# Expert weight tiles moved in pairs in a PEER layer: 2 MB transfers of 16 KB a partition, in three and two pairs of buffers

## The diff under test

Two U tiles, and two V tiles, are loaded by one transfer of 2 MB. `expert_u` is laid out on the host so that a partition's part of both tiles is one piece of 16 KB (`u_pairs`); the rows of `expert_v` already lie so. The buffers are used as three pairs (U) and two pairs (V). A pair's load waits until both of its buffers were read; before, each single load waited for one. The first pair of V is issued one U tile later than the first V tile was, and the second pair after the last U tile.

```diff
-        v_rows = io["expert_v"].rearrange("(g p r) d -> g r p d", p=P, r=2)
+        v_pairs = io["expert_v"].rearrange("(g p r) d -> g p r d", p=P, r=2)
...
+                def load_u(g):
+                    s = g % (RU // 2)
+                    sp.dma_start(ut[:, 2 * s:2 * s + 2, :], io["u_pairs"][g].rearrange("p r k n -> p r (k n)")).then_inc(ut_in[s], 16)
...
                 def load_v(e):
+                    s = (e + 2) % RV
                     if e < RV:
-                        sp.wait_ge(e_done, NE + (-6, -5, -2, -1)[e] + 1 + 4)
+                        sp.wait_ge(e_done, NE + (-5, -1)[e // 2] + 1 + 4)
                     else:
-                        sp.wait_ge(vl_out, e - RV + 1)
-                    sp.dma_start(ut[:, (e + 2) % RV, :], v_rows[e // 2, e % 2]).then_inc(v_in[e % RV], 16)
+                        sp.wait_ge(vl_out, e - RV + 2)
+                    sp.dma_start(ut[:, s:s + 2, :], v_pairs[e // 2]).then_inc(v_in[e // 2 % 2], 16)
...
-                    for e in range(max(8 * lo, RU), 8 * hi):
+                    for e in range(max(8 * lo, RU), 8 * hi, 2):
...
-                        sp.wait_ge(e_done, e - RU + 1 + 4)
-                        sp.dma_start(ut[:, e % RU, :], io["u_tiles"][e].rearrange("p k n -> p (k n)")).then_inc(ut_in[e % RU], 16)
+                        sp.wait_ge(e_done, e - RU + 2 + 4)
+                        load_u(e // 2)
...
                 for e in range(4, NE):
-                    load_v(e)
+                    if e % 2 == 0:
+                        load_v(e)
                     if e % 2 == 1 and e // 2 + 1 < NG:
                         gate_tiles(e // 2 + 1)
...
                 def v_hi(e):
-                    act.wait_ge(v_in[e % RV], 16 * (e // RV) + 16)
+                    if e % 2 == 0:
+                        act.wait_ge(v_in[e // 2 % 2], 16 * (e // RV) + 16)
...
-        "u_tiles": a["expert_u"][0].reshape(P // 2, P, 2, KT, P).transpose(0, 2, 4, 3, 1).reshape(P, P, KT, P),
+        "u_pairs": a["expert_u"][0].reshape(P // 2, P, 2, KT, P).transpose(0, 4, 2, 3, 1),
```

More of the change, by code:

```diff
@@ L1986, in peer @@
         xT_in = [tl.sem(f"i_xT_in{k}") for k in range(4)]
-        ut_in = [tl.sem(f"i_ut_in{k}") for k in range(RU)]
+        ut_in = [tl.sem(f"i_ut_in{k}") for k in range(RU // 2)]
         e_done = tl.sem("i_e_done")
@@ L2006, in peer @@
         gl_out = tl.sem("i_gl_out")
-        v_in = [tl.sem(f"i_v_in{k}") for k in range(RV)]
+        v_in = [tl.sem(f"i_v_in{k}") for k in range(RV // 2)]
         vh_out = tl.sem("i_vh_out")
@@ L2035, in _ @@
                     sp.dma_start(sk[:, ks, :], io["keysT"][:, ks, :]).then_inc(q_first[half], 16)
-                for e in range(2):
-                    sp.dma_start(ut[:, e, :], io["u_tiles"][e].rearrange("p k n -> p (k n)")).then_inc(ut_in[e], 16)
-                    if e == 0:
+                def load_u(g):
+                    s = g % (RU // 2)
+                    sp.dma_start(ut[:, 2 * s:2 * s + 2, :], io["u_pairs"][g].rearrange("p r k n -> p r (k n)")).then_inc(ut_in[s], 16)
+                for g in range(1):
+                    load_u(g)
+                    if g == 0:
                         for q in range(4):
@@ L2044, in _ @@
                 sp.dma_start(x1[:, 0, :], dr["x1"][0:P, :]).then_inc(x1_in[0], 16)
-                for e in range(2, RU):
-                    sp.dma_start(ut[:, e, :], io["u_tiles"][e].rearrange("p k n -> p (k n)")).then_inc(ut_in[e], 16)
+                for g in range(1, RU // 2):
+                    load_u(g)
                 def keys(p):
@@ L2092, in _ @@
                 load_v(0)
-                load_v(1)
                 sp.wait_ge(e_done, NE - 2 + 4)
@@ L2097, in _ @@
                 load_v(2)
-                load_v(3)
                 sp.wait_ge(hi_out, 1)
@@ L2143, in dense @@
                         pe.wait_ge(h_out, e + 1)
-                        pe.wait_ge(ut_in[e % RU], 16 * (e // RU + 1))
+                        if e % 2 == 0:
+                            pe.wait_ge(ut_in[e // 2 % (RU // 2)], 16 * (e // RU + 1))
                         for k in range(KT):
```

## The computation

```python
q = (xb @ w_query).reshape(tn, PEER_HEADS, 2, PK_HALF)
s = jnp.einsum('thkd,hknd->thkn', q, sub_keys)
top_s, top_i = lax.top_k(s, PK_TOPK)
...
best_s, best_j = lax.top_k(cand_s, PK_TOPK)
experts = jnp.take_along_axis(cand_i, best_j, axis=-1)
gates = jax.nn.softmax(best_s, axis=-1)
act = jax.nn.gelu(jnp.einsum('thkd,td->thk', expert_u[experts], xb), approximate=False)
return jnp.einsum('thk,thkd->td', gates * act, expert_v[experts])
```

## The kernel as it stood

| what | us |
|---|---|
| time, median of 3 runs | 5195.81 (5195.36 to 5199.35) |
| time of the profiled execution | 5191.07 |
| its span | 5189.3 |
| U stage, first to last matmul start (L2148) | 2886.7 to 4356.2 |
| V stage, first to last matmul start (L2165) | 4369.9 to 5160.3 |
| VectorE, low part of a V tile (L2414), one | 2.294 |
| VectorE, adding one gathered row tile (L2396), one | 2.346 |
| ScalarE, high part of a V tile (L2226), one | 1.909 |
| TensorE busy, whole span | 4809.3 (93%) |
| VectorE busy, whole span | 3154.5 (61%) |

### Profiler output for the unedited kernel

The page is one execution under the profiler, slowest core; times in us unless marked ns, Lnnn a source line. Parts: engine busy times, 40 slices in busy tenths (PEclk is TensorE's granted clock), DMA queues, the critical chain, the costliest instruction groups (busy, mean ns, idle before and its releaser), DMA issues. The chain is left out here.

```text
span 5189.3 us, 68015 instructions
## 1 busy us (share of the span) xinstructions
PE 4809.3 (93%) x27237; PEld 3840.4 (74%) x27237; DVE 3154.5 (61%) x4952; ACT 1242.0 (24%) x1530; POOL 1567.4 (30%) x1385
## 2 busy tenths in 40 slices
PE   8999999999968888899999899999988978899997
PEld 7999999999955556798789555555555545677776
DVE  2323343343436556433453698878978986888987
ACT  2222332232312222322343000000000002343443
POOL 0110000000023344000000122235655653788860
PEclk9999999999978788899999999999999989999999
DMA  5542333323258887524555799998999998999995
GB/s 188 201 146 100 113 103 104 103 100 103 97 188 286 316 322 282 196 110 164 178 196 188 291 418 418 421 389 346 376 384 388 403 397 356 408 409 407 408 410 212
DMA packets 328309, 1378.60 MB, mean 266 GB/s; under 512 B 65444, under 2 KB 110788, under 8 KB 202552
## 3 DMA queue, kind: packets, MB, share of 16 engines
q0 software_dynamic: 138464, 727.19, 35.2%
q1 hardware_dynamic: 158760, 614.92, 32.0%
q10 hardware_dynamic: 30768, 32.11, 1.8%
HBM read 1278.63 MB, written 111.66 MB: 268 GB/s over the span
## 5 line engine op out<-in xcount | busy, mean ns | idle before, releaser
L2148 PE MATMUL i_ps<-i_xT,i_ut 128*128 128x384 f32 x4096 | 1362.3, 494 | 87.5 <-issue 71.2
L2148 PEld LDWEIGHTS i_ps<-i_xT,i_ut 128*128 128x128 f32 x4096 | 791.0, 193 | 656.5 <-issue 124.8
L300 PE MATMUL a_acc<-a_xh,a_wh 128*128 128x288 f32 x3104 | 672.7, 298 | 18.6 <-DVE a_xl L526 13.6
L300 PE MATMUL a_acc<-a_xh,a_wl 128*128 128x288 f32 x3104 | 665.6, 296 | 0.0
L300 PE MATMUL a_acc<-a_xl,a_wh 128*128 128x288 f32 x3104 | 665.1, 296 | 0.0
L2561 POOL DMA_INDIRECT i_row<-in_expert_v,i_ei x320 | 483.5, 1511 | 297.0 <-DVE i_ps L2396 116.1
L300 PEld LDWEIGHTS a_acc<-a_xh,a_wh 128*128 128x128 f32 x3104 | 499.7, 189 | 30.1 <-issue 28.0
L300 PEld LDWEIGHTS a_acc<-a_xl,a_wh 128*128 128x128 f32 x3104 | 501.1, 189 | 0.0
L300 PEld LDWEIGHTS a_acc<-a_xh,a_wl 128*128 128x128 f32 x3104 | 500.9, 189 | 0.0
L2396 DVE SCALAR_TENSOR_TENSOR i_ps<-i_row,i_cf,i_ps 128x2048 f32<-128x2048 f32 x190 | 447.5, 2355 | 81.9 <-DMA i_row<-in_expert_v,i_ei 45.1
L2387 DVE CUSTOM_DVE_ANT_0 i_row<-i_row,i_ps 128x2048 f32<-128x2048 f32 x192 | 430.2, 2284 | 74.0 <-DMA i_row<-in_expert_u,i_ei 71.5
(11 more groups left out here) (341 smaller groups left out, 7411.8 us busy)
## 6 DMA issues: line engine op xcount, KB each, us to landing
i_ut<-in_u_tiles SPq DMA_DIRECT2D x128, 1024.0 KB
i_ut<-in_expert_v SPq DMA_DIRECT2D x128, 1024.0 KB
a_w<-in_w_in SPq DMA_DIRECT2D x97, 1024.0 KB, 5.0
f_w<-in_w_out SPq DMA_DIRECT2D x32, 1024.0 KB, 4.9
f_w<-in_w_query SPq DMA_DIRECT2D x32, 1024.0 KB, 5.2
tmp_Ha<-i_ho ACTq DMA_DIRECT2D x128, 192.0 KB
tmp_uT<-a_out POOLq DMA_DIRECT2D x65, 288.0 KB, 2.3
tmp_Wd<-in_zeros SPq DMA_DIRECT2D x16, 1024.0 KB, 7.5
```

What stands on the lines that cost most here:

```text
L300: last = nc.tensor.matmul(acc[:, 2 * slot + h, 0:HALF], weights[:, wslot, k * P:(k + 1) * P], x[:, k, h * HALF:(h + 1) * HALF], start=(k = ...
L2148: last = nc.tensor.matmul(p_h[:, e % 2, 0:ND], ut[:, e % RU, k * P:(k + 1) * P], xT[:, k, :], start=(k == 0), stop=(k == KT - 1))
```

## A guess before measuring

The prediction took the full DMA engines as the bound: -7 us for cheaper packets, +2 us for the late second V pair and nothing for order gave -5 us, so 5190 us, 8 times in 10 between 5145 and 5245.

## On the chip

Change in run time: +0.26%.

| | before | after |
|---|---|---|
| median of 27 runs, us | 5194.28 (5183.78 to 5217.18) | 5207.00 (5188.43 to 5222.90) |
| ratio, 95% interval | | 1.0026 (1.0017 to 1.0035) |
| profiled execution, us; its span | 5191.07; 5189.3 | 5195.52; 5193.8 |
| U stage, first to last matmul start | 2886.7 to 4356.2 = 1469.5 us | 2879.9 to 4340.6 = 1460.7 us |
| V stage, first to last matmul start | 4369.9 to 5160.3 = 790.4 us | 4354.9 to 5164.8 = 809.9 us |

The kernel became 0.26% slower, 13 us. In the two profiles the V stage is 19.5 us longer, and the U stage 9 us shorter.

The account below looks back on a forecast made before the run.

Parts of the forecast that it names:

- the later asking and the order of the loads: V stage: pair asked for 6.2 us later, gate tiles behind the same tiles; together counted as nothing.
- just in time: V stage: 14 us remain for a pair's load, and its 2 MB take 10 us at about half of 410 GB/s.
- The shrinking of the wait that larger pieces might have brought: V stage: gate-tile wait may shrink if a 16 KB piece takes a double turn against the gathers' 8 KB rows; counted as nothing.
- The way to slower that the prediction did name: V stage: pairs land after their 14 us; 1 us at each of 64 gives 5255 us; slower by over 0.2%: 0.34.
- Full engines: U and V stages: DMA engines are full and bytes unchanged, so only cheaper packets or a better order can shorten them.
- Cheaper packets: SyncE's queue, U and V stages: 16384 packets saved at an estimated 7 ns fixed each, 7 us over 16 engines.
- the late second pair: Change from U to V stage: the second V pair's late load costs 2 us.
- U tiles are asked for early enough: U stage: tiles are asked for four tiles (46 us) ahead, so nothing waits there.

## Looking back

### Why the prediction was wrong

The forecast was 5190 us, 4 us below the kernel before, with a range that ended at 5245. The time was 5207.0 us, 0.26% above before: inside the range, on the other side.

**The main cause.** A pair of V buffers is free only when the low part of its second tile is made, so its first tile is asked for one V step (6.2 us) later than before, with only four buffers in all. A load that lands late then holds up VectorE, and with it the next request of both SyncE and GpSimd, so that the DMA engines stand idle for moments in a stage that needs them all the time. With transfers left at 1 MB and only the asking moved to the pair's moment, the kernel took 1.0047 (1.0024 to 1.0071) of the time before and its V stage 814.7 us against 790.4. With a third pair of buffers (in the place of the final scale and shift vectors, which that kernel leaves out) the changed kernel took 0.9969 (0.9952 to 0.9986), and with the same vectors left out but two pairs 1.0033 (1.0019 to 1.0048).

**The step that failed: the later asking and the order of the loads were counted as nothing.** The prediction allowed 14 us from the asking to the need of a pair and 10 us for its 2 MB, called that just in time, and expected the wait for gate tiles to change by a little either way. The later asking alone cost 24 us of the V stage. Three things were missing. First, 2 MB took longer than 10 us: the one pair's load on the changed kernel's chain took 14.46 us, and for the 21 pairs that ScalarE waited for, 11.6 to 18.2 us passed from the issue to the end of the wait. Second, the 14 us held only while VectorE kept its pace: its program runs in order, so a late gate tile also holds up the low part that frees the pair of buffers, and the next pair is asked for later still. In the changed kernel's chain a gate tile landed 22.77 us after its issue, the DMA engines stood nearly idle for 4 us, the next pair was asked for at 4517.60 us, and the next gate tile then took 21.40 us. Third, the gathers hang on the same VectorE: GpSimd's wait for a free row buffer was 92.4 us before, 115.4 after, and 130.1 with single tiles asked for late. So the gathers' queue did not fill SyncE's gap: in that hole it was empty too, GpSimd having waited 10.16 us. No run changed the gathers alone, so their share in the 24 us stays open. The shrinking of the wait that larger pieces might have brought shows nowhere: ScalarE's wait for gate tiles was 131.1 us after, 128.5 with only V in pairs, and 111.7 before. The way to slower that the prediction did name, V pairs landing after their 14 us, is a neighbour of what happened, not the same: V tiles waited for were 76.8 us after but only 5.7 us in the kernel with single tiles asked for late, which was just as slow.

**Full engines were read rightly, and one thing that follows from them was left out of the sum.** The prediction read 98% busy at 392 GB/s and concluded that, with the bytes unchanged, only cheaper packets or a better order could shorten the stage. The other direction was named, but not added up: where the engines are full, a moment in which both queues are empty is not made up later. From 30 to 710 us after the first V matmul the mean rate was 409 GB/s before and 400 in the changed kernel. With single tiles asked for late it was 396 GB/s, with three pairs of buffers 412, and with the gate tiles put ahead of the pair 381, at a ratio of 1.0093.

**Cheaper packets: right in kind, but no shorter U stage came of them.** The prediction took 7 us. In the whole span SyncE's queue had 158760 packets before and 140328 after: the 16384 that it counted and 2048 of under 512 B, 16 for each transfer saved. They became cheaper by the MB. In the U stage, from 13 to 1403 us after its first matmul, the queue took 41.0 to 41.1 us of engine time a MB in the three profiles with single U tiles and 39.5 to 40.0 in the five with pairs; in the V stage it was 40.8 before and 40.4 after. An estimate from these is 1.2 x 134 + 0.4 x 134, about 210 us of engine time, 13 us over 16 engines; the shares are rounded, so it may be off by a third. That the kernel gains this is not shown: pairs of U alone gave 0.9981 (0.9963 to 1.0000), but the U stages with pairs (1460.7 to 1477.4 us) are no shorter as a group than those without (1469.5 to 1472.7). In the Trainium skill the page "DMA: Bandwidth & Descriptors" (section Rules for kernel authors) asks for at least 1 MiB in a DMA for the most bandwidth. The measured table of the same page (section Bandwidth), for DMAs issued from GpSimd, has 341 GB/s for 1 MB and 425 for 16 MB. In this case's trace, where loads stand in a queue beside row gathers, size made no such difference: the fullest slices of the U stage reached 421 GB/s with 1 MB loads and 424 with 2 MB.

**The start of the V stage: 2 us were taken for the late second pair, at most 1 seen.** From the last U matmul to the first V matmul it was 13.7 us before (4356.2 to 4369.9) and 14.3 us after (4340.6 to 4354.9), in one profile each.

**U tiles are asked for early enough: right, with one exception that was there before.** In the changed kernel TensorE waits 45.8 us once for a U pair near the stage's end. SyncE waits 89.7 us for the scatters there, ahead of the last U loads. In the kernel before it waits 86.4 us for them at the same place, and the eviction behind TensorE has one wait of 43.8 us.

### What to carry to other kernels

Merging two loads into one here also merged their buffers: before counting the packets saved, count how much later the first of them is asked for, and compare it with the queue's slack, not with its mean rate. Where the DMA engines are full and the buffers few, the moment of asking can be worth more than the size of a transfer that is already 1 MB: here one V step of delay cost 24 us of the V stage, and whether twice as large pieces gave any of it back is within the noise (1.0039 in pairs against 1.0047 singly, their intervals overlapping). If loads are to be merged, look for room for one more set of buffers (three pairs, 0.9969, though in a kernel that left out two vectors to make the room). Ask also what the late load holds up besides its own reader: here one engine's program freed the buffers of both queues. The Trainium skill says the general form in "DMA: Bandwidth & Descriptors" (section Rules for kernel authors): issue the DMA early and wait on its semaphore late; the trace agrees, with 790.4 against 814.7 us for nothing but the moment of asking.

### What was not expected of the hardware

- Half a megabyte of gate tiles behind 2 MB of V landed 17 to 23 us after its issue on the chain, though 2.5 MB at the 410 GB/s of the stage would be 6 us. The gathers' queue took 42.6% of the engines' time and SyncE's 53.6%; by that share the 2.5 MB would be 12 us. What makes up the rest was not measured: the bytes that still stood in the queue, or the gate tiles' smaller packets. With three pairs of buffers, where the gate tiles are issued ahead of the newest pair, such pieces are still 16 to 22 us long and stand twelve times on the chain, so the 2 MB just asked for are not all of it.
- A wait can change its name entirely without the time following it: 131.1 us for gate tiles became none, and 76.8 us for V tiles became 273.5, when the gate tiles were issued ahead of the V pair in SyncE's program, and the kernel lost another 0.7%.
- Each transfer of V or U tiles carries 16 packets of under 512 B besides its data: 128 transfers fewer took 2048 such packets away (65444 to 63396 in the whole span).
- ScalarE waits 57.9 us in all for V pairs even with three pairs of buffers, and the kernel is still faster than before. ScalarE has slack: in an undisturbed step it waits 3.1 to 3.3 us for TensorE before it makes a high part.
